# Decoder step on eight cores: VectorE runs one pair behind the matmuls in the stage between projection and recurrence, and its small preparations move into the projection

## The chip, the cores and the metric

The kernel is one program on the 8 cores of one Trainium2 chip. Each core has five engines with instruction queues of their own: TensorE (PE, matmuls; PEld, its weight loads), VectorE (DVE), ScalarE (ACT), GpSimd (POOL) and SyncE (SP), which here issues DMAs. They wait for each other by semaphores. The metric is device time in microseconds, from the first to the last instruction of the slowest core with what lies around that. A core's "span" is that core's own time.

## What is computed

One layer of a hybrid decoder, for a prompt of 512 tokens and 8 sample tokens; core c takes 64 prompt tokens and one sample. A combined projection of the normalised input gives receptance, key and value (r, k, v) of an RWKV-7 mixer, its low-rank inputs (decay, in-context rate, gate), and query, key and value of a differential attention. For the change only this part matters:

```python
w_log = -softplus(-(w0 + tanh(wd) @ w2)) - 0.5      # decay
a = sigmoid(a0 + ad @ a2)                           # in-context rate
kk = heads(k * k_k)
kk = kk * rsqrt(max(sum(kk * kk, -1), 1e-24))
k = k * (1 + (a - 1) * k_a)
k_past = cache_k[page_table]; v_past = cache_v[page_table]
o = diff_attend(q, [(k_past, v_past), (k, v)])      # the sample, over 2048 cached keys
```

After it come the recurrence over the tokens (8 chunks of 64), the output projection, cross-attention into 256 memory tokens, a SwiGLU feed-forward part and the last norm.

## The kernel before, in words

The program is a row of blocks with a barrier of all engines at the end of each. Three of them matter here.

**The projection** (lines 347 to 616) is a loop over 50 weight blocks of 1 MB, `for i in range(N_IN)`, written out for every engine. SP loads block i into one of three places (`Weights.load`, L221), ScalarE makes its high part (`hi`, L227), VectorE the low part (`lo`, L231), and TensorE does three products of it with the tokens (L607). VectorE then evacuates the result and mixes it with the token before (`shifted`, L429 to L442). ScalarE and VectorE make the parts of block i + 3 in turn i. TensorE's product of a block needs the evacuation of the last but one in its two pairs of banks. The attention of the prompt for eight heads runs inside blocks 17 to 28; its last output stands in bank 7 after block 28. At the end SP stores `p_last` (L277, semaphore `outs`).

**The stage that the change is about** (lines 616 to 848) works on eight pairs of heads, j = 0 to 7, each tile 128 x 514 (512 prompt tokens and the sample's two columns, in two spans of 258 and 256). For a pair:

- VectorE scales the keys, `kk` (`unscaled`, L795);
- ScalarE squares them, `kk_sq` (L751);
- TensorE sums the squares over a head, item "n" (L704), and does the low-rank products of the decay, "w", and of the rate, "a" (L709), each for both spans. The six items of a pair go round five PSUM banks, so an item waits until the one five before it has been read;
- VectorE reads the sums, bounded from below, into `kk_norm` (L815);
- ScalarE reads the products through sigmoids into `cum` and `iclr` (L759);
- VectorE makes the gain of the keys (L821), the keys (L823) and a running sum of the decays (L824).

The order on VectorE is written out by hand: in turn j it scales the keys of pair j + 1, reads the sums of pair j, waits for the rate of pair j, and does gain, key and scan of pair j. ScalarE's order in turn j: square of pair j + 1, then the four sigmoids of pair j.

Amid this the sample attends to its cached keys. GpSimd gathers 16 pages of keys and 16 of values, 512 KB each, into a ring of 16 places (L669), a value page when the key page in its place has been used. TensorE does the scores of pages 0 to 7 after the products of pair 3, and of pages 8 to 15 after those of pair 6: a "page round" of 64 matmuls (L685). VectorE copies a round's scores out of PSUM in four copies, after pair 4 and after pair 7 (L833). Then come the maximum (L784), the exponential on ScalarE (L763), the weights on TensorE (L723), the values (L733) and, beside these, the norms' inverse roots on ScalarE (L766, L768).

Ahead of the pair loop VectorE has a list: copies of the sample's key and value (L798), of the attention's output (L799), page numbers to row numbers (L802, L803), and the sample's query in 16 copies of one column each (L805, L808). ScalarE begins with the tanh (L745), SP with the load of the low-rank weights, `lora_up`, 512 KB (L656), and GpSimd with the load of the page list (L661), the clearing of the page weights (L662), a wait for `outs` and one for the row numbers.

**The recurrence** starts behind the barrier: SP loads the memory tokens (L916), ScalarE begins with L957. The weights of the later part are loaded only from a block behind the recurrence on.

Of the kernel before, what the change touches and what calls it, by code (L numbers as in the profile page):

```python
# [17 lines left out]
SEQ = 512  # L18
# [3 lines left out]
RW = D // 2  # L22
# [215 lines left out]
def decoder_kernel(nc, w, vec, con, mask, xt, xtok, g_fin, memt, kc, vc, mkc, mvc, s0, pages, w2a2, g2,  # L238
                   kv_o, y_o, wkv_p, wkv_s, shift, mk_o, mv_o):
    with ExitStack() as stack:  # L240
# [56 lines left out]
        W = Weights(nc, sem, "in", w, 0, N_IN, [early, room, room], 3, 3)  # L297
        maskb = room("key_mask", [128, SEQ])
        ex = room("exps", [128, SEQ])
        vtok = room("v_tok", [128, 4, 128])  # L300
        wT = early("weights_T", [128, 4, CH])
# [46 lines left out]
        with nc.Block() as block:  # L348
            @block.sync
            def _(sp):  # L350
# [18 lines left out]
            def _(pool):  # L369
                add_squares(pool, 1)  # L370

            @block.scalar
            def _(act):
# [31 lines left out]
                for i in range(N_IN):  # L405
# [8 lines left out]
                    if i + 3 < N_IN:  # L414
                        W.hi(act, i + 3)

            @block.vector
            def _(dve):
# [58 lines left out]

                dve.memset(p_row[:, 0:2], 0.0).then_inc(p_zero, 1)
# [23 lines left out]
                for i in range(N_IN):  # L502
# [6 lines left out]
                    if i + 3 < N_IN:  # L509
                        W.lo(dve, i + 3)  # L510

            @block.tensor
            def _(pe):
# [96 lines left out]
                for i in range(N_IN):  # L610
# [6 lines left out]
        ids = room("page_rows", [128, PAGES], i32)  # L617
        ids_f = room("page_rows_f", [128, PAGES])
        ids_raw = room("page_ids", [128, PAGES], i32)
        scol = room("sample_cols", [128, 8])  # L620
        sc = room("sample_scores", [16, PAST + 1])
        qz = room("sample_q", [128, HEADS, 16])
# [8 lines left out]
        wl2 = room("lora_up", [128, RW])  # L631
        kcr, vcr = kc.rearrange("a p n -> (a p) n"), vc.rearrange("a p n -> (a p) n")

        lora_in, ids_in = sem("lora_in"), sem("ids_in")
# [9 lines left out]
        A = Steps(sem("prep_act"), ["tanh", "sq0"] + [y for j in range(RT) for y in [f"sq{j + 1}"] * (j + 1 < RT) + [f"w{j}0", f"w{j}1", f"a{j}0", f"a{j}1"]]  # L644
                  + ["gd", "es", "ln", "rt", "o4"])
        V_ = Steps(sem("prep_dve"), ["kk0", "kvs", "yd", "idf", "ids", "qz0", "qz1", "qz2"]
                   + [y for j in range(RT) for y in [f"kk{j + 1}"] * (j + 1 < RT) + [f"nr{j}0", f"nr{j}1", f"ka{j}", f"k{j}", f"cum{j}"] + ["snew"] * (j == 0)
                      + ([f"sc{COPIED_AFTER[j]}{g}" for g in G4] if j in COPIED_AFTER else [])]
# [1361 lines left out]
```

## Time and profile before

| | us |
|---|---|
| median of 3 runs | 1576.82 |
| profiled execution | 1573.6 |
| span of its slowest core (core 3) | 1571.8 |
| spans of the cores | 1553.1 to 1571.8 |
| busy in the span: PE / DVE / ACT / POOL | 1442.6 / 949.5 / 721.5 / 103.0 |

The page describes core 3. Busy times are averages over stages of different kinds: the projection (to about 494 us) and the later part (from about 780 us) are matmuls with weights streamed in, the recurrence between about 588 and 776 us is a chain of small matmuls; the stage of the change lies between 497 and 588 us. In a row of the order of time stand start and length in microseconds, engine, line, operation, tiles and shapes; "x4" means four instructions in a row; in brackets the idle time of the engine before it and what ended that. Queues of DMA issues are SPq and POOLq.

### The profile page before, as it was taken

The numbers are of one execution on the slowest core, as the hardware profiler recorded it, in microseconds if no ns is written. First come the engines' busy times: TensorE is split into PE (matmuls) and PEld (weight loads), VectorE is DVE, ScalarE is ACT, GpSimd is POOL, SyncE is SP. The second block draws the span as 40 slices with busy tenths as digits, with TensorE's granted clock in tenths as the row PEclk, the third lists the DMA queues.
The fourth block names the chain that finished last, engine by engine and source line by source line (L and its number), as shares of the span: only waits on it lengthen the run. The fifth ranks groups of instructions, "written<-read, shape, count | busy, mean of one in ns | idle before, by whom it ended". The sixth has DMA issues, their size and how long they took to land.

```text
span 1571.8 us, 26862 instructions; the slowest of 8 cores (1553.1 to 1571.8 us)
## 1 busy us (share of the span) xinstructions
PE 1442.6 (92%) x11928; PEld 1109.1 (71%) x11928; DVE 949.5 (60%) x1035; ACT 721.5 (46%) x682; POOL 103.0 (7%) x110
## 2 busy tenths in 40 slices
PE   5899999999998768999899999998989999998996
PEld 4799999999997337888798877764545555454543
DVE  5543333444444547777686555574778878787775
ACT  5433222212121344555464445354567666666664
POOL 0100000000002422344100000000000000000000
PEclk9999999999998768999999999999989999999998
DMA  8234212433332831000178686689999999999992
GB/s 252 96 134 161 81 58 78 122 122 121 126 128 78 272 107 63 3 4 3 36 265 276 243 276 234 215 285 292 320 343 342 339 343 339 340 341 342 340 340 105
DMA packets 52971, 312.97 MB, mean 199 GB/s; under 512 B 7268, under 2 KB 11508, under 8 KB 18678
## 3 DMA queue, kind: packets, MB, share of 16 engines
q1 hardware_dynamic: 48216, 294.47, 55.8%
q0 software_dynamic: 4640, 16.79, 3.4%
q8 instruction: 94, 1.54, 0.4%
q14 instruction: 21, 0.17, 0.0%
HBM read 305.42 MB, written 5.81 MB: 198 GB/s over the span
## 4 chain that ended last, share of the span: by engine, by line
PE 28%; DMA 16%; DVE 3%; ACT 3%; issue 1%; DVEq 0%; ACTq 0%
DMA post_raw<-w 16%; PE ps L1707 10%; PE ps L1770 6%; PE ps L1897 6%; PE ps L1785 5%; DVE post_low L231 2%; ACT post_high L227 2%; PE ps L1855 0%; PE ps L1838 0%; ACT q_tokens L1440 0%; ACT L1442 0%; PE ps L1730 0%; ACT act_hi L1435 0%; DVE q_tokens L1655 0%; DVE act_lo L1565 0%
## 5 line engine op out<-in xcount | busy, mean ns | idle before, releaser
L231 DVE TENSOR_TENSOR post_low<-post_raw,post_high 128x2048 fp32r<-128x2048 f32 x212 | 481.9, 2289 | 128.4 <-ACT post_high L227 127.6
L227 ACT ACTIVATE post_high<-post_raw 128x2048 fp32r<-128x2048 f32 x212 | 404.2, 1915 | 265.7 <-DMA post_raw<-w 152.7
L231 DVE TENSOR_TENSOR in_low<-in_raw,in_high 128x2048 fp32r<-128x2048 f32 x50 | 114.5, 2292 | 203.1 <-ACT in_high L227 202.9
L607 PE MATMUL ps<-h_hi,in_high 128*128 128x256 f32 (+2 forms) x1072 | 219.0, 285 | 15.8 <-DVE h_lo L484 15.6
L607 PE MATMUL ps<-h_hi,in_low 128*128 128x256 f32 (+2 forms) x1072 | 219.9, 285 | 0.0
L607 PE MATMUL ps<-h_lo,in_high 128*128 128x256 f32 (+2 forms) x1072 | 218.0, 284 | 0.0
L227 ACT ACTIVATE in_high<-in_raw 128x2048 fp32r<-128x2048 f32 x50 | 95.7, 1915 | 257.9 <-DMA in_raw<-w 257.9
L607 PEld LDWEIGHTS ps<-h_hi,in_high 128*128 128x128 f32 x1072 | 169.2, 191 | 18.6 <-DVE in_low L231 16.6
L607 PEld LDWEIGHTS ps<-h_hi,in_low 128*128 128x128 f32 x1072 | 167.1, 191 | 6.5 <-issue 6.5
L607 PEld LDWEIGHTS ps<-h_lo,in_high 128*128 128x128 f32 x1072 | 166.8, 191 | 0.0
L1897 PE MATMUL ps<-post_high,act_hi 128*65 128x512 f32 x352 | 99.7, 406 | 14.9 <-DVE post_low L231 12.9
L1897 PE MATMUL ps<-post_high,act_lo 128*65 128x512 f32 x352 | 97.2, 398 | 0.0
L1160 PE MATMUL ps<-inverse 64*64 64x64 f32 x2560 | 92.3, 222 | 4.6 <-ACT inverse L970 2.2
L1897 PE MATMUL ps<-post_low,act_hi 128*65 128x512 f32 x352 | 96.3, 395 | 0.0
L1160 PEld LDWEIGHTS ps<-inverse 64*64 64x64 f32 x2560 | 82.1, 135 | 14.0 <-ACT inverse L970 6.6
L1897 PEld LDWEIGHTS ps<-post_high,act_hi 128*65 128x65 f32 x352 | 44.2, 137 | 58.7 <-DVE post_low L231 24.2
L1770 PE MATMUL ps<-mem_hi,post_high 128*128 128x256 f32 x256 | 73.3, 286 | 1.8 <-DVE post_low L231 1.8
L1897 PEld LDWEIGHTS ps<-post_high,act_lo 128*65 128x65 f32 x352 | 48.4, 137 | 34.7 <-issue 1.6
L1770 PE MATMUL ps<-mem_lo,post_high 128*128 128x256 f32 x256 | 72.7, 284 | 0.0
L1770 PE MATMUL ps<-mem_hi,post_low 128*128 128x256 f32 x256 | 72.5, 283 | 0.0
L1897 PEld LDWEIGHTS ps<-post_low,act_hi 128*65 128x65 f32 x352 | 48.0, 136 | 34.2 <-issue 1.0
L1707 PE MATMUL ps<-post_high,hidden_hi 128*65 128x512 f32 x176 | 49.3, 402 | 8.1 <-DVE post_low L231 7.7
(313 smaller groups left out, 1959.0 us busy)
## 6 DMA issues: line engine op xcount, KB each, us to landing
post_raw<-w SPq DMA_DIRECT2D x212, 1024.0 KB, 24.7
in_raw<-w SPq DMA_DIRECT2D x50, 1024.0 KB, 5.0
k_v_lora<-xt SPq DMA_DIRECT2D x4, 1028.0 KB, 15.7
mem<-memt SPq DMA_DIRECT2D x1, 2048.0 KB, 11.5
mk_o<-mem_keys SPq DMA_DIRECT2D x1, 2048.0 KB
cached_mem_keys<-mkc SPq DMA_DIRECT2D x1, 2048.0 KB, 15.4
cached_mem_values<-mvc SPq DMA_DIRECT2D x1, 2048.0 KB, 22.2
mv_o<-mem_values SPq DMA_DIRECT2D x1, 2048.0 KB
```

Source lines behind the costliest of these rows:

```text
L227: act.activation(self.hi_of(i), self.raw_of(i), ACT.Copy).then_inc(self.hi_done, 1)
L231: dve.tensor_tensor(self.lo_of(i), self.raw_of(i), self.hi_of(i).bitcast(f32), ALU.subtract).then_inc(self.lo_done, 1)
L607: mm = pe.matmul(ps[:, 2 * (turn[i] % 2) + s, 0:m], wt[:, k * 128:k * 128 + 128], at[:, k, a:a + m], start=(n == 0), stop=(n == len(steps) ...
L1160: mm = pe.matmul(ps[rows, 4 * q + b, n * CH:n * CH + CH], sl[rows, left, j, :], sl[rows, right, j, :], start=True, stop=True)
L1707: mm = pe.matmul(ps[T, banks[n], :], at[:, k, 0:NTOK], wt[:, n * 512:n * 512 + 512], start=(first and y == 0), stop=(last_ and y == 2))
L1770: mm = pe.matmul(ps[:, mem_bank("mk", n), 0:MEM], wt[:, k * 128:k * 128 + 128], mem[:, k, :], start=(k == 0 and y == 0), stop=(k == KT - 1 ...
L1785: mm = pe.matmul(ps[:, mem_bank("mv", n // 4) + m, :], mem[:, 4 * (n % 4) + k, m * 128:m * 128 + 128], wt[:, k * 512:k * 512 + 512], start ...
L1897: mm = pe.matmul(ps[T, 2 * (n % 2) + c // 4, :], at[:, c % 4 * 4 + k, 0:NTOK], wt[:, k * 512:k * 512 + 512], start=(c % 4 == 0 and y == 0 ...
```

## The change

Seven preparations leave the stage. GpSimd loads the page list as its first instruction of the kernel. SP loads the low-rank weights after weight block 33, behind a wait for the attention's last output. ScalarE does the tanh after the high part of block 33, VectorE the whole list (`prepared`) after the low part of block 33. The small tiles lie in `y_mixed`, the low-rank weights where the attention's mask was.

In the stage, keys are scaled two pairs ahead. Turn t of VectorE reads the sums of pair t, scales pair t + 2 and does gain, key and scan of pair t - 1; the scores are copied by ScalarE, at the end of its turns 4 and 7. GpSimd waits for `outs` alone before it gathers and clears the page weights after the sixteenth gather. TensorE's waits for the list go.

```diff
+        PREPARED_AT, PREPARED = 30, ["kvs", "yd", "idf", "ids", "qz0", "qz1", "qz2"]
...
                     W.load(sp, i)
+                    if i == PREPARED_AT + 3:
+                        sp.wait_ge(P.sem, P.at(f"o{HEADS - 1}"))
+                        sp.dma_start(wl2[:, :], w2a2).then_inc(lora_in, 16)
...
             def _(pool):
+                pool.dma_start(ids_raw[:, :], pages.to_broadcast([128, PAGES])).then_inc(ids_in, 16)
                 add_squares(pool, 1)
...
                         W.hi(act, i + 3)
+                    if i == PREPARED_AT:
+                        act.wait_ge(SH.sem, SH.at(f"ps.{3 * RT}"))
+                        act.activation(lora[AA, :], lora[AA, :], ACT.Tanh).then_inc(tanh_done, 1)
...
+                def prepared():
+
+                    def made(ins, name):
+                        ins.then_inc(PR.next(name), 1)
+                        dve.wait_ge(PR.sem, PR.at(name))
+                    made(dve.tensor_copy(kv_s[:, :, :], kvf[:, :, SEQ:TOK]), "kvs")
+                    dve.wait_ge(P.sem, P.at(f"o{HEADS - 1}"))
+                    made(dve.tensor_copy(yf[:, HEADS:2 * HEADS, 0:CH], ps[:, 7, :].rearrange("p (a b) -> p a b", a=HEADS)), "yd")
+                    dve.wait_ge(ids_in, 16)
+                    made(dve.tensor_copy(ids_f[:, :], ids_raw[:, :]), "idf")
+                    made(dve.tensor_scalar(ids[:, :], ids_f[:, :], float(PAGE), C("row"), ALU.mult, ALU.add), "ids")
+                    made(dve.memset(qz[:, :, :], 0.0), "qz0")
+                    for c, rows in enumerate((AA, BB)):
+                        for h in range(HEADS):
+                            ins = dve.tensor_copy(qz[rows, h, 2 * h + c:2 * h + c + 1], q_own[rows, h, CH:CH + 1])
+                        made(ins, f"qz{c + 1}")
...
                         W.lo(dve, i + 3)
+                    if i == PREPARED_AT:
+                        prepared()
...
-                sp.dma_start(wl2[:, :], w2a2).then_inc(lora_in, 16)
                 sp.wait_ge(outs, n_outs[0])
...
-                pool.dma_start(ids_raw[:, :], pages.to_broadcast([128, PAGES])).then_inc(ids_in, 16)
-                pool.memset(ws[:, :, :], 0.0).then_inc(ws_zeroed, 1)
                 pool.wait_ge(outs, n_outs[0])
-                pool.wait_ge(V_.sem, V_.at("ids"))
...
+                    if n == SLOTS - 1:
+                        pool.memset(ws[:, :, :], 0.0).then_inc(ws_zeroed, 1)
...
-                    if m_ == 2:
-                        pe.wait_ge(V_.sem, V_.at("yd"))
...
-                        pe.wait_ge(V_.sem, V_.at("qz2"))
...
-                act.activation(lora[AA, :], lora[AA, :], ACT.Tanh).then_inc(A.next("tanh"), 1)
...
+                    if j in COPIED_AFTER:
+                        r = COPIED_AFTER[j]
+                        act.wait_ge(P.sem, P.at(f"sp{r}"))
+                        for g in G4:
+                            at = (8 * r + 2 * g) * PAGE
+                            act.activation(sc[:, at:at + 2 * PAGE], ps[32 * g:32 * g + 16, r, 0:2 * PAGE], ACT.Copy)\
+                               .then_inc(A.next(f"sc{r}{g}"), 1)
...
                 unscaled(0)
...
+                unscaled(1)
+                for step_ in range(RT + 1):
+                    if step_ < RT:
+                        for s, (a, m) in enumerate(SPANS):
+                            dve.wait_ge(P.sem, P.at(f"n{step_}{s}"))
+                            step(dve.tensor_scalar(nr[:, step_, a:a + m], ps[:, ITEM_BANKS[items.index((step_, "n", s)) % NB], 0:m], 1e-24, None,
+                                                   ALU.max), f"nr{step_}{s}")
+                    if step_ + 2 < RT:
+                        unscaled(step_ + 2)
+                    if step_ == 0:
+                        continue
+                    j = step_ - 1
                     dve.wait_ge(A.sem, A.at(f"a{j}1"))
```

## Rows read from the trace of the kernel before

**Rows 1.** The cores: span and mean granted TensorE clock; median of a die.

```profile
core 3: 1571.8 us, clock 0.963
...
die 1 (median of its cores): 1559.5 us, clock 0.964
```

**Rows 2.** Stretches, core 3: length, busy us of each engine, granted clock, DMA share, GB/s.

```profile
497.50:515.00 17.50, 14.17 (x49) 8.36 (x50) 10.09 (x35) 6.88 (x13) 11.25 (x12) 0.51 0.68 209
```

**Rows 3.** Order of time, core 3, start of the stage: start, length, engine, line.

```profile
497.55 0.49 DVE L795 TENSOR_SCALAR kk<-k_v_lora,vt 128x514 f32<-128x514 f32 x1 [0.33 <-PEq L348]
...
498.76 2.08 PE L704 MATMUL ps<-kk_sq,cn 128*128 128x258 f32 x4 [4.03 <-ACT kk_sq L751]
...
502.62 1.01 POOL L669 DMA_INDIRECT page_ring<-kc,page_rows  x1 [3.29 <-DVE sample_q L808]
...
503.15 0.74 DVE L795 TENSOR_SCALAR kk<-k_v_lora,vt 128x514 f32<-128x514 f32 x1
```

**Rows 4.** Order of time, core 6, one undisturbed pair.

```profile
513.98 0.46 DVE L795 TENSOR_SCALAR kk<-k_v_lora,vt 128x514 f32<-128x514 f32 x1
...
514.36 0.75 DVE L815 TENSOR_SCALAR kk_norm<-ps 128x258 f32<-128x258 f32 x2
...
514.48 0.63 ACT L751 ACTIVATE kk_sq<-kk 128x514 f32<-128x514 f32 x1 [2.80 <-DVE kk L795]
...
516.61 0.49 DVE L821 TENSOR_SCALAR key_gain<-iclr,vt 128x514 f32<-128x514 f32 x1 [1.49 <-ACT iclr L759]
...
517.74 1.22 DVE L824 TENSOR_TENSOR_SCAN cum<-cn,cum 128x514 f32<-128x514 f32 x1
...
518.88 0.47 DVE L795 TENSOR_SCALAR kk<-k_v_lora,vt 128x514 f32<-128x514 f32 x1
```

**Rows 5.** Order of time, low-rank products and page rounds: cores 3, 6, 6, 3.

```profile
507.94 2.08 PE L709 MATMUL ps<-k_v_lora,lora_up 64*128 64x258 f32 x6
...
526.69 1.15 PE L709 MATMUL ps<-k_v_lora,lora_up 64*128 64x258 f32 x8
...
539.76 3.65 PE L685 MATMUL ps<-page_ring,sample_q 128*16 128x256 f32 x64
...
548.05 5.82 PE L685 MATMUL ps<-page_ring,sample_q 128*16 128x256 f32 x64
```

**Rows 6.** Order of time, core 3, ScalarE amid the loop.

```profile
518.82 0.47 ACT L759 ACTIVATE cum<-ps,vt 128x256 f32<-128x256 f32 x1 [1.74 <-PE ps L704]
...
521.02 0.48 ACT L759 ACTIVATE iclr<-ps,vt 128x258 f32<-128x258 f32 x1 [1.72 <-PE ps L709]
```

**Rows 7.** Page gathers: duration least, median, most (core 3); landing (core 6); sixteenth issue (core 3).

```profile
L669 POOL DMA_INDIRECT page_ring<-kc,page_rows x16: 933/937/1867, 502.6 to 522.2; - x16
...
DMA to landing us min/median/max: 4.4/7.1/9.0
...
522.19 0.94 POOL L669 DMA_INDIRECT page_ring<-kc,page_rows  x1 [0.27 <-issue]
```

**Rows 8.** Order of time, core 3, after the last pair.

```profile
554.54 0.85 DVE L815 TENSOR_SCALAR kk_norm<-ps 128x258 f32<-128x258 f32 x2 [3.51 <-PE ps L704]
...
556.41 0.83 ACT L759 ACTIVATE iclr<-ps,vt 128x258 f32<-128x258 f32 x2
...
559.59 1.74 DVE L833 COPY sample_scores<-ps 16x256 f32<-16x256 f32 x4
...
561.37 2.27 DVE L784 TENSOR_REDUCE sample_cols<-sample_scores 16x1 f32<-16x2049 f32 x1
...
588.44 0.63 ACT L957 ACTIVATE decay<-cum 128x512 f32<-128x512 f32 x1 [3.52 <-PEq L653]
```

**Rows 9.** Core 3, amid the projection: VectorE, ScalarE; then the low-rank weights' load.

```profile
345.91 2.29 DVE L231 TENSOR_TENSOR in_low<-in_raw,in_high 128x2048 fp32r<-128x2048 f32 x1 [4.33 <-ACT in_high L227]
...
343.96 1.92 ACT L227 ACTIVATE in_high<-in_raw 128x2048 fp32r<-128x2048 f32 x1 [7.62 <-DMA in_raw<-w]
...
lora_up<-w2a SPq DMA_DIRECT2D x1, 512.0 KB, 3.1
```

More of the change, by code:

```diff
@@ L297, in decoder_kernel @@
         W = Weights(nc, sem, "in", w, 0, N_IN, [early, room, room], 3, 3)
+        ex = room("exps", [128, SEQ])
+        lora_up_at = room.at
         maskb = room("key_mask", [128, SEQ])
-        ex = room("exps", [128, SEQ])
         vtok = room("v_tok", [128, 4, 128])
+        over_mixed = Room(nc, yf_at)
+        ids = over_mixed("page_rows", [128, PAGES], i32)
+        ids_f = over_mixed("page_rows_f", [128, PAGES])
+        ids_raw = over_mixed("page_ids", [128, PAGES], i32)
+        qz = over_mixed("sample_q", [128, HEADS, 16])
+        assert over_mixed.at <= yf_at + HEADS * OWN * 4
+        wl2 = nc.alloc_sbuf_tensor_at("lora_up", [128, RW], f32, offset=lora_up_at)
+        lora_in, ids_in = sem("lora_in"), sem("ids_in")
+        PREPARED_AT, PREPARED = 30, ["kvs", "yd", "idf", "ids", "qz0", "qz1", "qz2"]
+        PR, tanh_done = Steps(sem("sample_prepared"), PREPARED), sem("tanh_done")
         wT = early("weights_T", [128, 4, CH])
@@ L643, in decoder_kernel @@
                   + ["snew"] * (j == 0) + ([f"sp{ROUND_AFTER[j]}"] if j in ROUND_AFTER else [])] + ["ws", "wn", "pv", "ot"])
-        A = Steps(sem("prep_act"), ["tanh", "sq0"] + [y for j in range(RT) for y in [f"sq{j + 1}"] * (j + 1 < RT) + [f"w{j}0", f"w{j}1", f"a{j}0", f"a{j}1"]]
+        A = Steps(sem("prep_act"), ["sq0"] + [y for j in range(RT) for y in [f"sq{j + 1}"] * (j + 1 < RT) + [f"w{j}0", f"w{j}1", f"a{j}0", f"a{j}1"]
+                                                     + ([f"sc{COPIED_AFTER[j]}{g}" for g in G4] if j in COPIED_AFTER else [])]
                   + ["gd", "es", "ln", "rt", "o4"])
-        V_ = Steps(sem("prep_dve"), ["kk0", "kvs", "yd", "idf", "ids", "qz0", "qz1", "qz2"]
-                   + [y for j in range(RT) for y in [f"kk{j + 1}"] * (j + 1 < RT) + [f"nr{j}0", f"nr{j}1", f"ka{j}", f"k{j}", f"cum{j}"] + ["snew"] * (j == 0)
-                      + ([f"sc{COPIED_AFTER[j]}{g}" for g in G4] if j in COPIED_AFTER else [])]
+        V_ = Steps(sem("prep_dve"), ["kk0", "kk1"]
+                   + [y for j in range(RT + 1) for y in [f"nr{j}0", f"nr{j}1"] * (j < RT) + [f"kk{j + 2}"] * (j + 2 < RT)
+                      + [f"ka{j - 1}", f"k{j - 1}", f"cum{j - 1}"] * (j > 0) + ["snew"] * (j == 1)]
                    + ["smax", "sneg", "sinv", "sscl", "sscl2", "comb", "comb_n"]
@@ L782, in softmax @@
                     r16 = slice(0, 16)
-                    dve.wait_ge(V_.sem, V_.at("sc13"))
+                    dve.wait_ge(A.sem, A.at("sc13"))
                     did(dve.reduce_max(scol[r16, 0:1], sc[:, :], AX.X), "smax")
@@ L797, in _ @@
                 unscaled(0)
-                did(dve.tensor_copy(kv_s[:, :, :], kvf[:, :, SEQ:TOK]), "kvs")
-                did(dve.tensor_copy(yf[:, HEADS:2 * HEADS, 0:CH], ps[:, 7, :].rearrange("p (a b) -> p a b", a=HEADS)), "yd")
-                dve.wait_ge(ids_in, 16)
-                did(dve.tensor_copy(ids_f[:, :], ids_raw[:, :]), "idf")
-                step(dve.tensor_scalar(ids[:, :], ids_f[:, :], float(PAGE), C("row"), ALU.mult, ALU.add), "ids")
-                did(dve.memset(qz[:, :, :], 0.0), "qz0")
-                for c, rows in enumerate((AA, BB)):
-                    for h in range(HEADS):
-                        ins = dve.tensor_copy(qz[rows, h, 2 * h + c:2 * h + c + 1], q_own[rows, h, CH:CH + 1])
-                    step(ins, f"qz{c + 1}")
-                for j in range(RT):
-                    if j + 1 < RT:
-                        unscaled(j + 1)
-                    for s, (a, m) in enumerate(SPANS):
-                        dve.wait_ge(P.sem, P.at(f"n{j}{s}"))
-                        step(dve.tensor_scalar(nr[:, j, a:a + m], ps[:, ITEM_BANKS[items.index((j, "n", s)) % NB], 0:m], 1e-24, None, ALU.max),
-                             f"nr{j}{s}")
+                unscaled(1)
[10 more added lines that the diff above has]
+                    j = step_ - 1
                     dve.wait_ge(A.sem, A.at(f"a{j}1"))
```

13 lines of the change are left out of this document (1 added, 12 removed).

## The prediction

> **What bounds the kernel now.** I read the cores first, then the busy time by stretch, then the order of time inside the stage that the change touches, then who waits for whom.
>
> The view of the cores says whose time counts: core 3, 1571.8 us from first to last instruction, while the other die's median is 1559.5 [rows 1]. The profiled execution took 1573.6 us, so 1.8 us lie around the span; the median of the runs shown, 1576.82, is 3.2 us above it. I make the sum against 1573.6 and add the 3.2 at the end.
>
> The stage between projection and recurrence runs on core 3 from 497.55 (VectorE's first instruction) to 588.44 (ScalarE's first instruction of the recurrence): 90.9 us [rows 3, 8]. In its first 17.5 us TensorE's granted clock is 0.51 of full speed, so nearly all of it at 1.2 GHz [rows 2]. No engine is busy throughout: it is a chain that goes from engine to engine, and two places in it are long.
>
> *The start.* VectorE scales the keys of the first pair at 497.55 and those of the second only at 503.15, 5.1 us after the first are done [rows 3]: in between stand the copies, the page rows and the sample query that the change moves. TensorE has begun at 498.76; the first page gather leaves at 502.62 [rows 3].
>
> *The pair loop.* On core 6, where nothing disturbs it, one pair takes 4.90 us (scaling at 513.98, the next at 518.88), and ScalarE's square has just sat idle 2.80 us for VectorE's scaled keys [rows 4]. The cycle is: scaled keys, square, sigmoids on ScalarE, then gain, key and scan on VectorE, and only then the next pair's keys. VectorE's own work in that period is 0.38 (keys to norm) + 0.75 (two norms) + 1.13 (gain start to scan start) + 1.14 (scan start to next keys) = 3.4 us [rows 4]; the other 1.5 us it waits.
>
> **The change part by part.**
>
> *The loop's order.* Keys are scaled two pairs ahead and gain, key and scan run one pair behind, so the ring above is opened; what is late next is the busier of VectorE, 3.4 us a pair, and TensorE. TensorE's pair is norms plus low-rank products: at 1.2 GHz 2.08 + 2.08 = about 4.1 us, at 2.4 GHz 1.15 for the eight products and as much for the norms, 2.3 us [rows 3, 5]. (At 1.2 GHz six of the eight products took 2.08; at 2.4 GHz all eight ran as pairs in the time of four, so I take 2.08 for the eight when nothing holds the last two.) So a pair costs 4.1 us at the low clock, where TensorE is the bound, and 3.4 at the high one, where VectorE is, against 4.9 now. ScalarE, with a square of 0.63 and four sigmoids at 0.83 the two [rows 4, 8], has 2.3 us of work a pair and bounds neither.
>
> *The start.* With the list gone, keys 2 follow keys 1 at once; the 5.1 us are no longer between them. The norm products start where they do now, 1.3 us into the stage, because keys 1 and the first square still precede them. Tanh stood beside the scaling of keys 1 and is worth nothing. The page list, the low-rank weights' load and the waits of TensorE for them go as well; the weights' load took 3.1 us and landed about when it was first used, so it too is worth nothing here.
>
> *Where the list goes.* VectorE does it after the low part of block 33. Its next low part there waits 4.33 us for ScalarE, and ScalarE has sat 7.62 us before for weights from HBM [rows 9]; the evacuation of block 31 that stands behind the list is needed by the product of block 34. The list is at most 5.1 us, its wait for the page list included, and that wait is long over. So nothing on the path; if the cover fails, up to 5.1 us of waiting matmuls. The load of 512 KB goes past the weights of block 33 and ahead of those of block 34 in SP's queue: 3.1 us [rows 9] in a gap of the same 7.62; nothing, or 3.1 without the gap. The page list's DMA goes ahead of GpSimd's sums of squares at the kernel's start, which wait for data anyway: nothing, at worst its issue time, under 1 us.
>
> *The gathers.* They need no VectorE any more, only the end of the last store: they can leave between 0.6 and 2 us into the stage, now 5.1 [rows 3]. GpSimd needs 19.6 us to issue sixteen (502.62 to 522.19), and a gather lands 4.4 to 9.0 us after its issue, median 7.1 [rows 3, 7]. So page 8 is there at about 1.3 + 9.1 + 7.1 = 17.5 us and page 16 at 1.3 + 19.6 + 9.0 = 29.9. Clearing the page weights now stands behind the sixteenth gather; its half microsecond is hidden, as the weights are used some 25 us later.
>
> *First page round.* TensorE is ready at 1.3 + 4 x 4.1 = 17.7 us if the clock stays low, level with the pages. A round took 3.65 us on core 6 (high clock) and 5.82 on core 3 (low for most of it) [rows 5]; I take 4.7. End: 22.4.
>
> *Three pairs, second round.* Between 3 x 3.4 and 3 x 4.1; I take 11.3, so 33.7, later than page 16. Round: 38.4. ScalarE now has four score copies after pair 4; two activations of 258 columns took 0.83 us [rows 8], so four copies cost about 1.7 us, ahead of the square of pair 6, which TensorE needs a pair later.
>
> *After the last pair.* Today the second round ends at 548.05 + 5.82 = 553.87 and the stage 34.6 us later. Row by row: the last norms are out at 555.39, the maximum of the scores starts at 561.37, with VectorE's score copies (from 559.59) right ahead of it [rows 8]. After the change VectorE holds gain, key and scan of pairs 6 and 7 behind the last norms, 1.13 + 1.14 and 1.13 + 1.22 = 4.6 us, so the maximum starts at 560.0: 1.4 us earlier, not the whole 1.8 of the copies. ScalarE's copies follow its last sigmoid (557.24) and end by 559, beside this. The rest, 34.6 - 1.4 = 33.2, is as now; the last value pages are released by the second round as today and land before they are used. End of the stage: 38.4 + 33.2 = 71.6 us, against 90.9.
>
> *What core 3 adds.* 5.2 us of today's 90.9 are three stops of 1.74 us on ScalarE between sigmoids of one pair, 518.82 and 521.02 being two of them [rows 6], while TensorE waits behind it; the cause is not in the trace and cores of the other die show none. Nothing in the change addresses it. From both sides: it goes (0) or stays whole (5.2). I let it stay, as the nearest row is this core's own: 71.6 + 5.2 = 76.8, a gain of 14.1 us.
>
> *What follows* starts from this stage's barrier, so the gain moves the end by as much. Sum: 1573.6 - 14.1 = 1559.5 in the profiled execution; + 3.2 = 1562.7 as a median. The other die is 12 us ahead now [rows 1] and gains too, so it does not become the last. Its own range: at the low clock all along the stage ends at 17.7 + 5.82 + 12.3 + 5.82 + 33.2 + 5.2 = 80.0, a gain of 10.9, 1565.9; with the stops gone, 1557.5.
>
> **Rules weighed.** The row shows that a gather holds GpSimd 933 ns at the shortest and 1867 at the longest [rows 7]. The Trainium skill, SBUF — State Buffer, sections "SBUF: two separate sides" and "Who interferes with whom", says that VectorE in a two-port mode locks GpSimd out of their common port, so that descriptors of GpSimd's DMAs are written late. By that rule a denser VectorE delays the pages; the trace agrees as far as the spread goes. The second is with the first rival.
>
> **The rivals.**
>
> *The full clock.* TensorE is fed more closely, and after its first stretch stays at 2.4 GHz. For it: it was at 1.2 GHz behind a stop of 4 us and core 6's second page round, matmul on matmul, ran in 3.65 us [rows 2, 3, 5]. Then pages bound the rounds: first 17.5 + 3.65, three pairs 10.2, second at 31.4 + 3.65, + 33.2 = 68.2, and with the stops absorbed in ScalarE's slack the gain is 22.7: 1554. The Trainium skill, TensorE: Matmul & The Clock Gate, section "Part 1: The HAM clock gate", has it that activity releases the throttle; by that rule this rival is the outcome, 1554. Against it: VectorE's 3.4 us leave TensorE a third idle.
>
> *Pages late.* If each gather held GpSimd 1867 ns, sixteen would leave 16 x 0.93 = 15 us later, page 16 would come at 45, 11 us behind TensorE: gain 3, 1574; half of that delay costs 3.7, 1566.4. Against it: only single gathers are that long now.
>
> *The loop stays at its period.* VectorE's norms of the next pair now stand ahead of this pair's gain, and if the wait only changes its name, the pair stays at 4.9. Left are the start, 5.1, the 1.7 us of copies amid the loop and the 1.4: 8.2, 1568.6. Against it: the 3.4 of VectorE's own work.
>
> *Slower: the projection breaks.* The list and the load hold the matmuls of blocks 33 and 34: 5.1 + 3.1, and TensorE falls to 1.2 GHz as after the stop at the projection's end, where 17.5 us ran at half speed [rows 2], 8.6 lost: 16.8 in all against 14.1, so 1579.5. It decides from a stop of 5.5 us on. Against it: the idle times of [rows 9].
>
> **How the numbers follow.** Forecast 0.60; full clock 0.12; pages late 0.07; loop unchanged 0.16; slower 0.05. Time 1562.7. The range takes in the forecast's own 1557.5 to 1566, the loop's 1568.6 and, with some 2 us of doubt on either end, most of the full clock: 1552 to 1571. A measurement of this kernel tells about 2% (32 us) from no change; no case reaches 1545 or 1608, so faster 0.02, same 0.97, slower 0.01.
>
> **What would show it.** Right: the second scaling of keys half a microsecond after the first; gathers within 2 us of the stage's start; the pair period at 3.4 to 4.1; ScalarE's square no longer idle for the scaled keys; the maximum right behind the last scan; stage 68 to 80 us on the slowest core; matmuls of blocks 33 to 35 without a gap. Wrong: a period near 4.9, page rounds waiting on gathers for more than 3 us, a pause in the projection, or a stage shorter by what a later one gives back.

## The result, and the profile after

The changed kernel took 1570.63 us (median of 11 runs, 1569.06 to 1631.01), the kernel before beside it 1582.34 (11 runs); the ratio is 0.9944, with a 95% interval of 0.9928 to 0.996. Some executions of either kernel ran slow, with one die at a lower granted clock; the ratios, and the medians in the table of the experiments, leave them out, while the expectations quote medians with them. By the ratio the change saves 8.8 us where 14.1 were forecast. The time lies inside the range, but 7.9 us above the forecast of 1562.7: the size was wrong. The profiled execution took 1571.03 us.

The cores of the changed kernel (span, granted clock), to set beside [rows 1]:

```profile
core 0: 1569.2 us, clock 0.964
...
core 3: 1564.6 us, clock 0.968
...
die 0 (median of its cores): 1564.2 us, clock 0.965
...
die 1 (median of its cores): 1553.0 us, clock 0.968
```

The last core is now core 0, the other die is 11 us ahead. From here on "the stage" is the time from VectorE's first scaling of keys to ScalarE's first `decay`. On cores 0 to 3 it went from 85.0 to 90.9 us to 76.4 to 82.4, on cores 4 to 7 from 79.8 to 82.3 to 67.5 to 71.0: the change gave 12.0 us on one die and 8.7 on the other (means of four cores), and the die that gained less sets the time.

Where the rest stayed is seen in the order of time of core 3 (start, length, engine, line), beside [rows 3, 6]:

```profile
496.39 0.89 DVE L828 TENSOR_SCALAR kk<-k_v_lora,vt 128x514 f32<-128x514 f32 x2 [0.33 <-PEq L359]
...
497.15 1.01 POOL L698 DMA_INDIRECT page_ring<-kc,page_rows  x1 [450.72 <-SPq L686]
...
500.06 0.48 DVE L828 TENSOR_SCALAR kk<-k_v_lora,vt 128x514 f32<-128x514 f32 x1
...
502.15 2.04 PE L733 MATMUL ps<-kk_sq,cn 128*128 128x258 f32 x4
...
515.41 0.93 POOL L698 DMA_INDIRECT page_ring<-kc,page_rows  x1 [0.27 <-issue]
...
516.98 0.43 DVE L836 TENSOR_SCALAR kk_norm<-ps 128x258 f32<-128x258 f32 x1 [16.44 <-remote]
...
517.46 1.22 PE L738 MATMUL ps<-k_v_lora,lora_up 64*128 64x256 f32 x2 [12.21 <-issue]
...
520.67 0.84 ACT L785 ACTIVATE cum<-ps,vt 128x258 f32<-128x258 f32 x2 [17.21 <-remote]
...
578.78 0.63 ACT L976 ACTIVATE decay<-cum 128x512 f32<-128x512 f32 x1 [3.88 <-PEq L686]
```

The second keys follow the first at once (x2 in the first row), and the first gather leaves 0.76 us after them: both as forecast. TensorE's norms of the second pair run at 502.15 for 2.04 us. VectorE, which waits for them, starts at 516.98, 12.8 us after they end and after 16.44 us of idling; TensorE in turn waits for VectorE, and ScalarE takes up low-rank products at 520.67 that TensorE had done by 505.3. So a hand-over, the step in which one engine takes up what another has finished, comes late. "remote" and "issue" mean that nothing in the trace ended the wait; on this die that can also be a missing record, as its trace holds 7521 to 7586 updates of semaphores a core and that of the other die 7775 to 7777. All three engines stand while GpSimd goes on issuing gathers every 1.21 us, the sixteenth at 515.41. Three stops of 1.74 us have become one of some 13.

The same order on core 7, beside [rows 4, 5, 8]:

```profile
497.66 0.88 DVE L828 TENSOR_SCALAR kk<-k_v_lora,vt 128x514 f32<-128x514 f32 x2 [0.33 <-PEq L359]
...
505.75 0.54 DVE L828 TENSOR_SCALAR kk<-k_v_lora,vt 128x514 f32<-128x514 f32 x1
...
506.37 1.14 PE L733 MATMUL ps<-kk_sq,cn 128*128 128x258 f32 x4
...
508.51 0.74 DVE L836 TENSOR_SCALAR kk_norm<-ps 128x258 f32<-128x258 f32 x2
...
509.18 0.50 DVE L828 TENSOR_SCALAR kk<-k_v_lora,vt 128x514 f32<-128x514 f32 x1
...
512.50 0.48 DVE L828 TENSOR_SCALAR kk<-k_v_lora,vt 128x514 f32<-128x514 f32 x1
...
515.01 5.33 PE L716 MATMUL ps<-page_ring,sample_q 128*16 128x256 f32 x64 [2.00 <-DMA page_ring<-kc,page_rows]
...
529.03 3.65 PE L716 MATMUL ps<-page_ring,sample_q 128*16 128x256 f32 x64
...
537.53 1.25 DVE L849 TENSOR_TENSOR_SCAN cum<-cn,cum 128x514 f32<-128x514 f32 x1
...
538.70 2.25 DVE L817 TENSOR_REDUCE sample_cols<-sample_scores 16x1 f32<-16x2049 f32 x1
...
565.21 0.63 ACT L976 ACTIVATE decay<-cum 128x512 f32<-128x512 f32 x1 [3.38 <-PEq L686]
```

Here nothing stops. Keys are scaled at 505.75, 509.18 and 512.50: a pair takes 3.3 to 3.4 us, where it took 4.90. The first page round waits 2.00 us for a page and starts at 515.01, 17.35 us into the stage (on cores 4 to 6 it waits 5.48, 3.84 and 4.32 us); the second starts 31.4 us into it and waits for none. The maximum of the scores (538.70) starts right behind the last scan, and from the end of the second round (532.68) to `decay` it is 32.5 us.

Stretches of core 7 and then one of core 3 (length, busy time of PE, PEld, DVE, ACT and POOL, granted clock, DMA share, GB/s), beside [rows 2]:

```profile
497.60:505.00 7.40, 6.13 (x32) 4.05 (x32) 2.45 (x6) 4.65 (x8) 5.23 (x6) 0.55 0.57 181
...
505.00:515.00 10.00, 7.09 (x34) 4.09 (x33) 9.60 (x19) 6.69 (x15) 8.11 (x8) 0.99 0.98 333
...
504.00:521.00 17.00, 2.47 (x9) 1.18 (x8) 0.80 (x3) 0.33 (x1) 10.18 (x12) 0.60 1.01 319
```

On core 7 the clock is low for 7.4 us only and full in the pair loop behind it; the DMA engines are then busy 0.98 of the time. Core 3's stop has the same gathers at the same rate (1.01 and 319 GB/s) and next to no work.

Amid the projection (VectorE, ScalarE, the low-rank weights' load), beside [rows 9]:

```profile
335.64 0.17 DVE L501 COPY sample_kv<-keys_values 128x32 f32<-128x32 f32 x1
...
337.31 1.20 DVE L510 COPY sample_q<-q_own 64x1 f32<-64x1 f32 x16
...
344.84 2.29 DVE L231 TENSOR_TENSOR in_low<-in_raw,in_high 128x2048 fp32r<-128x2048 f32 x1 [3.84 <-ACT in_high L227]
...
342.89 1.91 ACT L227 ACTIVATE in_high<-in_raw 128x2048 fp32r<-128x2048 f32 x1 [8.98 <-DMA in_raw<-w]
...
lora_up<-w2a SPq DMA_DIRECT2D x1, 512.0 KB, 5.8
```

The list (its first and last row are shown) runs from 335.64 to 338.51 and VectorE's next low part still waits 3.84 us for ScalarE, which has waited 8.98 for weights. Between 320 and 420 us TensorE is busy for 99.7 us, before the change for 99.6. The step costs nothing, as forecast.

### The profile page after: what moved, and what is told of

It is laid out like the page before. It is cut to its first block, busy times and chain, and to the rows that moved or that the text cites. A ratio compares the mean times of both kernels' runs of the same rounds, so it can differ in the third digit from the quotient of the medians.

```text
span 1569.2 us, 26861 instructions; the slowest of 8 cores (1546.9 to 1569.2 us)
## 1 busy us (share of the span) xinstructions
PE 1445.4 (92%) x11928; PEld 1114.0 (71%) x11928; DVE 946.0 (60%) x1027; ACT 724.7 (46%) x690; POOL 103.7 (7%) x110
## 4 chain that ended last, share of the span: by engine, by line
PE 29%; DMA 16%; DVE 3%; ACT 3%; issue 1%; DVEq 0%; ACTq 0%
DMA post_raw<-w 16%; PE ps L1726 9%; PE ps L1916 7%; PE ps L1789 6%; PE ps L1804 5%; DVE post_low L231 2%; ACT post_high L227 1%; PE ps L1874 0%; PE ps L1857 0%; ACT q_tokens L1459 0%; PE ps L1749 0%; ACT L1461 0%; ACT act_hi L1454 0%; PE ps L1825 0%; DVE q_tokens L1674 0%
## 5 line engine op out<-in xcount | busy, mean ns | idle before, releaser
L1916 PE MATMUL ps<-post_high,act_hi 128*65 128x512 f32 x352 | 99.1, 403 | 17.6 <-DVE post_low L231 13.7
```

What stands on the lines that cost most here:

```text
L1916: mm = pe.matmul(ps[T, 2 * (n % 2) + c // 4, :], at[:, c % 4 * 4 + k, 0:NTOK], wt[:, k * 512:k * 512 + 512], start=(c % 4 == 0 and y == 0 ...
```

## The experiments

Two theories of the loss stood against each other: that the gathers of pages stop one die, and that part of the gain is given back later, since the stretch from the first streamed weights to the end took 792.1 us after and 786.7 before (means of the eight cores). A third, that the loop had kept its period, was already against [rows 4] and the rows above.

| run | median us | ratio to the kernel before, 95% | stage, cores 0 to 3 | cores 4 to 7 |
|---|---|---|---|---|
| e1 pad | 1591.76 | 1.0117 (1.0046 to 1.0188) | 103.5 to 119.1 | 94.5 to 96.6 |
| e2 gathers late | 1563.45 | 0.9932 (0.9897 to 0.9968) | 78.9 to 83.7 | 78.3 to 81.2 |
| e3 plain, SyncE | 1552.85 | 0.9875 (0.9807 to 0.9943) | 67.7 to 70.7 | 68.5 to 71.8 |
| e4 old loop | 1569.99 | 0.9996 (0.9967 to 1.0025) | 84.3 to 91.8 | 75.9 to 77.2 |
| e5 the change again | 1562.71 | 0.9962 (0.9927 to 0.9996) | 67.9 to 70.7 | 75.3 to 82.0 |
| e6 four under way | 1555.66 | 0.9889 (0.9858 to 0.992) | 68.1 to 71.1 | 71.7 to 73.4 |
| e7 before, plain | 1568.53 | 0.9966 (0.9925 to 1.0006) | 81.8 to 84.4 | 79.3 to 84.1 |
| e9 two | 1568.62 | 0.9983 (0.9939 to 1.0027) | 82.9 to 85.2 | 85.1 to 87.3 |
| e10 six | 1560.68 | 0.9919 (0.9879 to 0.9959) | 69.6 to 71.5 | 71.7 to 82.8 |
| e11 eight | 1564.39 | 0.994 (0.9893 to 0.9987) | 68.3 to 69.7 | 77.3 to 84.4 |
| e12 before, four | 1566.06 | 0.995 (0.9918 to 0.9983) | 80.9 to 84.5 | 82.3 to 86.1 |
| e13 old loop, four | 1556.95 | 0.9893 (0.9791 to 0.9996) | 73.7 to 75.5 | 75.3 to 76.5 |
| e14 plain, GpSimd | 1552.0 | 0.9875 (0.9843 to 0.9906) | 66.2 to 70.7 | 67.2 to 70.9 |
| e15 five | 1554.86 | 0.9896 (0.9865 to 0.9926) | 69.4 to 75.8 | 67.4 to 70.9 |
| e16 near pages | 1570.43 | 0.9918 (0.9882 to 0.9953) | 67.6 to 71.8 | 76.7 to 82.0 |

The runs went to several chips in five calls, and the kernel before had medians of 1569.97 to 1580.78 in them: ratios are compared across calls, times within one (e1 to e4; e5, e6, e7, e9; e10 to e13; e14 and e15; e16). A stage length is that of one profiled execution.

**e1: is the gain given back?**

```diff
+                for i in range(PAD):        # PAD = 6
+                    did(dve.memset(nr[:, :, :], 0.0), f"pad{i}")
```

> The changed kernel with six clearings of a dead tile of 4112 columns at the end of VectorE's part of the stage, each waiting for the one before: the stage of every core becomes longer by P, some 13 to 26 us by the profile of this run, and nothing else changes. Theory one to one (what follows starts from the stage's barrier): the time rises above the changed kernel's 1570.6 by P. Theory given back (in the last 250 us the weights of all cores come from HBM at a rate that a shift changes): it rises by clearly less than P, by 0.6 P if the changed kernel's own loss, 5.5 of 12, is the rule. The start of the stage is untouched, so its profile also says whether cores 0 to 3 stop again for over 8 us about 7 us into the stage: if the stops are a habit of this program, yes on at least two of them; if they were an accident of one execution, no.

VectorE's clearings on core 7 (first and last of six):

```profile
563.95 3.48 DVE L870 MEMSET kk_norm<- 128x4112 f32 x1 [0.80 <-issue]
...
585.99 3.48 DVE L870 MEMSET kk_norm<- 128x4112 f32 x1 [0.92 <-DVE kk_norm L870]
```

Each costs 4.41 us with its wait, six 26.4. The time is 1.0117 of the kernel before, 18 us more; with the 6 to 9 us that the change saves (0.9962 in e5, 0.9944 above) the pad added 24 to 27. The interval of the ratio is 22 us wide, too wide to decide this alone; but the stretch from the first streamed weights to the end took 782.8 us here, with the stage 26 us longer or more on every core, and 784.9 in e5. So one to one holds, and the give-back falls. The stops were there again on cores 0 to 3.

**e2, e3, e4: the gathers.** e2 and e3 change where and how the key pages are fetched, e4 puts back VectorE's old loop.

```diff
 e2
                 pool.wait_ge(outs, n_outs[0])
+                pool.wait_ge(V_.sem, V_.at("ka0"))
 e3
+                for n in range(PAGES):
+                    sp.dma_start(ring[:, n, :], kcr[n * PAGE:(n + 1) * PAGE, :]).then_inc(key_in[n // 8], 16)
-                for n in range(2 * PAGES):
+                for n in range(PAGES, 2 * PAGES):
 e4
                 unscaled(0)
-                unscaled(1)
...
+                    if j + 1 < RT:
+                        unscaled(j + 1)
```

> The changed kernel, with GpSimd's first gather held until VectorE has done the gain of the first pair, some 6 us into the stage, about where it left before. Theory gathers (the sixteen gathers at full DMA rate beside the first pairs are what stops cores 0 to 3): the stops come some 5 us later, so the first pairs run undisturbed; the first page round ends 5 us later on cores 4 to 7 and the stage there is 72 to 76 us instead of 67 to 71. If early gathers make the stops longer than late ones, cores 0 to 3 gain what the others lose, and the time is within 3 us of 1570. Rival (the stops have nothing to do with the gathers): they stay at the same place, 7 us into the stage, and the time rises by 4 to 5 us.

> The changed kernel with the sixteen key pages loaded by plain DMAs of SyncE, page n from place n, instead of GpSimd's indirect ones: the list of pages is left out for the keys (for the values it stays). The same 8.4 MB come at the same time over another queue. Theory software queue (what stops cores 0 to 3 is the gathers' own queue with its descriptors): the stops of over 8 us vanish there, their stage falls to 68 to 72 us, and the time to 1560 to 1563. Rival traffic (8 MB at full rate is what stops them, by whatever queue): the stops stay, the stage of cores 0 to 3 stays at 76 to 83, and the time within 3 us of 1570.

> The changed kernel with VectorE's loop in the order of before (keys one pair ahead, norms, then gain, key and scan of the same pair); the list in the projection, the early gathers and the score copies on ScalarE stay. My forecast: the pair period goes back to about 4.9 us, the second keys still follow the first within a microsecond, and the start, the copies and the tail keep 5.1 + 1.7 + 1.4 = 8.2 us of the gain; the stage of cores 4 to 7 is 72 to 76 us. Rival (the stage of the changed kernel is bound by the pages, 8.4 MB at about 335 GB/s, and no longer by the loop): the stage of cores 4 to 7 stays at 68 to 71 us, and the time within 2 us of the changed kernel's.

e3 was as the queue theory had it, and better: no core stops, and the time is 17.6 us below the kernel before. So 8.4 MB at full rate stop nothing by themselves. e2: the gathers left at 8.7 to 9.9 us, later than meant, the first pairs ran undisturbed on every core, and then all waited for pages (first round at 27.0 to 29.5 us); the two dies come out alike, as there is hardly any loop left for the gathers to disturb. No long stop came, neither later nor at the old place, so neither of the two expectations held. e4 is as slow as the kernel before, although it starts its gathers 4 us earlier and its second keys 5: cores 4 to 7 gain 5 us of stage by that, and on cores 0 to 3 all of it is lost to longer stops (means 87.7 and 87.9). On core 6 it shows the loop alone, VectorE's keys of four pairs:

```profile
507.87 0.47 DVE L828 TENSOR_SCALAR kk<-k_v_lora,vt 128x514 f32<-128x514 f32 x1
...
512.81 0.52 DVE L828 TENSOR_SCALAR kk<-k_v_lora,vt 128x514 f32<-128x514 f32 x1
...
517.79 0.52 DVE L828 TENSOR_SCALAR kk<-k_v_lora,vt 128x514 f32<-128x514 f32 x1
...
522.74 0.46 DVE L828 TENSOR_SCALAR kk<-k_v_lora,vt 128x514 f32<-128x514 f32 x1
```

The period is back at 4.9, against 3.3.

**e5, e6, e7, e9: the change again, and a bound on the gathers under way.** A gather is under way from its issue until its page has landed.

```diff
 e6 (FLYING = 4), e9 (2), e10 (6), e11 (8), e15 (5)
                     if n >= SLOTS:
                         pool.wait_ge(P.sem, P.at(f"sp{(n - SLOTS) // 8}"))
+                    elif n >= FLYING:
+                        pool.wait_ge(page_in[n - FLYING], 16)
 e7: the kernel before with e3's loads, behind
+                sp.wait_ge(V_.sem, V_.at("ids"))
```

> The changed kernel itself, beside the others on the same chip (the kernel before ran there at 1570.6, not at 1576 to 1582). If its gain does not hang on the chip: 6 to 11 us below the kernel before, 1560 to 1565, with stops of over 8 us on at least two of cores 0 to 3, and the stretch from the first streamed weights to the end near 785 us as in the experiments on that chip; the 792 of its first profile then belonged to that execution and not to the change. If the stretch is 790 or more again, the change does lengthen it.

> The changed kernel, with each key page's gather issued only when the page four places before it has landed, so that four are under way at most (8 or more are now, by landings 8 to 12 us after issues 1.2 us apart). Theory backlog (what delays the engines' semaphores on cores 0 to 3 is the pile of gathers under way): the stops shrink to under 4 us in sum, the stage on cores 0 to 3 falls to 70 to 74 us, and the time to some 8 us below the changed kernel's. Rival (it is each gather's own work in GpSimd's queue, however many are under way): the stops are spread over as long a time, and the time is within 3 us of the changed kernel's. On cores 4 to 7 the pages come later by at most 3 us.

> The kernel before with the sixteen key pages loaded by plain DMAs of SyncE from fixed places, issued where the gathers are issued (after the page list); the list is left out for the keys only. It sizes what the stops of cores 0 to 3 cost the kernel before, and so what the change is worth where there are none. Theory of the forecast (the stops are 5 of the 91 us before): the stage of cores 0 to 3 falls to 80 to 83 us as on cores 4 to 7, and the time by 3 to 8 us to 1563 to 1567; the change without stops (e3, 1552.9) is then worth 10 to 14 us. Rival (the stops of before are hidden behind the late pages): the time stays within 2 us of 1570.6, and the change without stops is worth 16 to 18.

> As with four under way, but two. Theory backlog: the stops are gone altogether on cores 0 to 3; but two pages under way no longer fill the DMA engines (a page alone lands 4.4 us after its issue in the kernel before), so eight pages take about 18 to 20 us and sixteen 36 to 40, the second round comes at 37 to 41 us, and the stage is 75 to 79 us on all cores. Rival (each gather's own work): stops remain between the pairs.

e5: again one die stops and the other does not, but on this chip it is cores 4 to 7. The stretch after the stage took 784.9 us, so the 792.1 did not belong to the change; e16, in a call in which the kernel before ran at 1580.8, has 792.6.

e6 is the version that beats both kernels: 7 us below the change in the same call by the medians, 11.5 by the ratios. GpSimd and VectorE of its core 5, of the die that stops in e5; then the median landing on core 1 of e6 and on core 7 of the changed kernel, whose traces hold nearly all landings:

```profile
509.88 0.94 POOL L701 DMA_INDIRECT page_ring<-kc,page_rows  x1 [1.37 <-DMA page_ring<-kc,page_rows]
...
510.92 0.48 DVE L831 TENSOR_SCALAR kk<-k_v_lora,vt 128x514 f32<-128x514 f32 x1
...
514.29 0.50 DVE L831 TENSOR_SCALAR kk<-k_v_lora,vt 128x514 f32<-128x514 f32 x1
...
517.62 0.48 DVE L831 TENSOR_SCALAR kk<-k_v_lora,vt 128x514 f32<-128x514 f32 x1
...
526.09 0.94 POOL L701 DMA_INDIRECT page_ring<-kc,page_rows  x1 [2.42 <-DMA page_ring<-kc,page_rows]
...
page_ring<-kc,page_rows POOLq DMA_INDIRECT x16, 6.2
...
page_ring<-kc,page_rows POOLq DMA_INDIRECT x16, 7.8
```

GpSimd now waits for landings, at most 2.42 us, the pairs run at 3.3 to 3.4 us beside it, and a page lands after 6.2 us instead of 7.8. e9 (two) has no stops either, but its second page round starts only at 44.9 to 46.8 us, more than the 37 to 41 expected, and its stage is 83 to 87 us, not 75 to 79. e7's ratio puts it 5 us below the kernel before, inside the 3 to 8 that I had for the stops of before, but its interval includes no gain at all. By ratio (0.9966 to e3's 0.9875) the change without stops is worth 14 us, by the mean stage (82.5 to 70.0) 12.5.

**e10, e11, e15: the dose.**

> The changed kernel with at most six key pages under way instead of four. Theory backlog as a dose (the more pages under way, the later the engines' semaphores on one die): between the 1555.7 of four and the 1568.9 of the changed kernel, which has no bound; the disturbed die's stage at 70 to 78 us, with stops of 1 to 5 us there. Rival (a threshold near four pages, where the DMA engines are just full): stops as in the changed kernel, 76 to 82 us on one die. Rival (any bound will do, since it is the unbounded pile that hurts): as with four, 68 to 73 us on all cores.

> As with six, but eight, which is what the changed kernel has under way by its landings. Theory dose: 75 to 82 us of stage on one die, 67 to 71 on the other, the time within 4 us of the changed kernel's. Rival (any bound will do): 68 to 73 on all cores, and 1555 to 1558.

> The changed kernel with at most five key pages under way. With four no core stopped, with six one die did (72 to 83 us). If the stops begin with the pile, five lies between: 70 to 77 us on that die, 1555 to 1560. If it is a threshold at what fills the DMA engines, which four do, five is as six: 72 to 83 us and 1559 to 1562.

Six, core 7: VectorE's first late norm.

```profile
518.52 0.43 DVE L839 TENSOR_SCALAR kk_norm<-ps 128x258 f32<-128x258 f32 x1 [11.56 <-remote]
```

With five, one core of four is clearly longer (75.8 us, its neighbours 69.4 to 70.8); with six, three (76.2 to 82.8, the fourth 71.7); with eight, all four, as without a bound. So for the sixteen key pages the loss grows from above four on, in one profile for each bound and on three chips; by ratio five costs nothing yet.

The bound changes two things at once: how many gathers are under way, and how closely GpSimd issues them. The number alone does not decide, as the values show, which have no such bound in any run. On core 3 of e3, on the die that stops in e1 and e4, seven value gathers were issued before the first landed at 524.1 (by the packets of their queue), and VectorE's keys kept to 3.3 us (first and seventh issue; keys):

```profile
514.52 1.02 POOL L702 DMA_INDIRECT page_ring<-vc,page_rows  x1 [17.90 <-PE ps L717]
...
515.66 0.48 DVE L829 TENSOR_SCALAR kk<-k_v_lora,vt 128x514 f32<-128x514 f32 x1
...
518.97 0.48 DVE L829 TENSOR_SCALAR kk<-k_v_lora,vt 128x514 f32<-128x514 f32 x1
...
523.97 1.44 POOL L702 DMA_INDIRECT page_ring<-vc,page_rows  x1 [0.27 <-issue]
```

There GpSimd issues eight gathers in a row, not sixteen. No run holds the number and changes the run of issues.

**e12, e13: the parts without stops.** e12 is the kernel before, e13 is e4, both with the bound of four.

> The kernel before with at most four key pages under way. It shows whether the stops of before have the same cause. Theory backlog: the stage of the disturbed die falls from 85 to 91 us to 80 to 85, as on the other die, and the time to 1564 to 1569, as with plain DMAs (e7, 1568.6). The change without stops is then worth 10 to 13 us (against the 1555.7 of the paced changed kernel), and my 14.1 was for the loop and the start right to 1 to 4 us. Rival: the stops of before come from elsewhere (the page list, the denser start), and the time stays at 1570 to 1575.

> The changed kernel with at most four key pages under way and VectorE's loop in the order of before: the start (list, early gathers, copies on ScalarE) alone, without stops. My forecast has 8.2 us for the start, the copies and the tail, and the rest of the gain for the loop. On the undisturbed die of e4 the stage was 75.9 to 77.2 us against 79.8 to 82.3 in the kernel before and 67.5 to 71 in the changed one, so 5 and 7. Expected here: 75 to 79 us on all cores, and 1560 to 1565. Rival (with the gathers paced the pages are late, and the loop no longer counts): 70 to 74, and 1555 to 1558.

With four under way the old kernel takes 1566.06, the start alone brings it to 1556.95 (9.1 us, from three runs; below the 1560 expected), and the loop to e6's 1555.66 (1.3, from another call). By the stage it is 83.6, 75.3 and 70.9 us (means of the eight cores): 8.3 for the start, 4.4 for the loop. e13's interval reaches from 0.9791 to 0.9996, so the stage is the better guide to this split.

**e14, e16: queue, form or place?** "The queue" was my theory after e3; two runs put it to the test.

```diff
 e14
+                    if n < PAGES:
+                        pool.dma_start(ring[:, n, :], kcr[n * PAGE:(n + 1) * PAGE, :]).then_inc(page_in[n], 16)
+                    else:
                         pool.indirect_dma_start(...)
 e16
-                    made(dve.tensor_copy(ids_f[:, :], ids_raw[:, :]), "idf")
+                    for n in range(PAGES):
+                        ins = dve.memset(ids_f[:, n:n + 1], float(n))
+                    made(ins, "idf")
```

> The changed kernel with the sixteen key pages still issued by GpSimd, in the same place and without a bound, but as plain DMAs from fixed places; the page list is left out for the keys only. Plain DMAs of SyncE stopped nothing (e3). Theory queue (GpSimd's queue with its pile of pages is the cause, whatever the form of the DMA): stops on one die as in the changed kernel, its stage at 75 to 82 us, and the time 1563 to 1571. Rival (it is the indirect form, one address for each row): no stops, 67 to 72 us on all cores, and 1551 to 1556.

> The changed kernel with its indirect gathers, unbounded as they are, but with the numbers 0 to 15 in place of the core's list of pages, for keys and values: the pages are read from the same places as in the runs with plain DMAs (e3, e14), and what the list says is left out. Theory form (an indirect gather has one address for each row, and a pile of such gathers delays the semaphores of one die): stops as in the changed kernel, 75 to 82 us of stage on one die, 1562 to 1571. Rival (it is where the listed pages lie, and not the form): no stops, 67 to 72 us on all cores, and 1551 to 1556.

e14, core 1: the sixteen issues and two scalings of keys; then least, median and longest landing on core 4, whose trace holds all sixteen.

```profile
500.02 8.55 POOL L699 DMA_DIRECT2D page_ring<-kc  x16 [453.96 <-SPq L686]
...
510.82 0.47 DVE L831 TENSOR_SCALAR kk<-k_v_lora,vt 128x514 f32<-128x514 f32 x1
...
514.12 0.48 DVE L831 TENSOR_SCALAR kk<-k_v_lora,vt 128x514 f32<-128x514 f32 x1
...
DMA to landing us min/median/max: 5.0/14.4/22.7
```

GpSimd's own queue, with most of the sixteen pages under way at once (issued within 8.55 us, half of them landing after 14.4 or more), stops no core: the queue theory falls. e16, core 5: the same places with indirect gathers.

```profile
510.92 0.43 DVE L838 TENSOR_SCALAR kk_norm<-ps 128x258 f32<-128x258 f32 x1 [10.03 <-issue]
...
518.94 0.48 ACT L787 ACTIVATE cum<-ps,vt 128x258 f32<-128x258 f32 x1 [15.14 <-remote]
```

The stops are back, so it is neither the place of the pages nor the number of pages under way as such: it takes the indirect form. What of that form does it, no run separates; an indirect issue also holds GpSimd longer than a plain one (0.94 us against 0.53).

## Why the prediction held in most steps and failed in one

**Right.** The second keys at once (0.4 us on all cores); gathers at 0.8 to 1.5 us; the list, the load and the page numbers' DMA at no cost; the pair at 3.3 to 3.7 us on cores 4 to 7 from the fourth scaling of keys on (3.6 to 4.5 just before it); the tail of 33.2 us (32.5 to 33.5); the end moved by as much as the stage (e1). The stage without stops was forecast at 71.6 us and came to 67.5 to 71.0, mean 69.4. It lies between my forecast and the rival of the full clock (68.2), and for the rival's reason: TensorE was at 2.4 GHz in the pair loop (0.99 on core 7), not at the 1.2 GHz of my 4.1 us a pair, and on all four cores the first round waited for a page. On core 7 that rival's working has both rounds (17.5 and 31.4 us forecast, 17.35 and 31.4 measured); that my 71.6 came within some 2 us of the mean is in part luck.

**Wrong: "What core 3 adds".** I counted 5.2 us of stops, said that the cause was not in the trace and that nothing in the change addresses it, and carried them over. Three things were wrong in that step. The stops were mis-sized before: against the mean of cores 4 to 7 (81.4 us) core 3 lost 9.5, of which ScalarE's three stops were 5.2. They were not a constant: against 69.4 core 3 lost 13.0 after. And the change does address the cause, the wrong way round: it lets the gathers leave 4.3 us earlier, beside the first pairs, and a pair waits at every hand-over from engine to engine (e4 shows the longer stops with the early start alone). With 81.4 - 69.4 = 12.0 gained and 13.0 - 9.5 = 3.5 more lost to stops, the stage of core 3 gains 8.5 us; that only divides what the two profiles show, and the ratio has 8.8. The rows gave a hint: one die had the stops and the other had none while both gathered. I took the slowest core's row as the nearest one, and did not ask what ran beside it.

**The rivals.** "The loop stays at its period" came within 2 us of the measured time and was still wrong: the period fell by 1.5 us. "Pages late" holds in part: on cores 4 to 7 the first round waits 2.0 to 5.5 us for a page, on three of them more than the 3 us that the prediction named as a sign of being wrong. That a busy VectorE delays GpSimd, which was weighed there, fits the gathers (shortest, median and longest duration, first and last start; core 3 and core 7 of the changed kernel):

```profile
L698 POOL DMA_INDIRECT page_ring<-kc,page_rows x16: 933/937/1017, 497.2 to 515.4; - x16
...
L698 POOL DMA_INDIRECT page_ring<-kc,page_rows x16: 933/939/1872, 498.4 to 518.7; - x16
```

From the first to the sixteenth issue core 3, where VectorE stands, takes 18.2 us, and core 7, where it is busy, 20.3: 2 us, not the 15 of that rival. "Slower" did not come, as the projection has no new gap.

**What stays open.** Why indirect gathers delay the other engines' hand-overs, and why on one die alone, no run shows. In every profile with such stops that die is also the one whose trace lacks records: in the changed kernel the landings of three of sixteen key pages are complete on core 3, all sixteen on core 7. Records are missing there in e6 and e14 too, where nothing stops, but fewer. So the recording itself may have a part in the stops; all executions here come with recorded spans, and none can be set against one without. The Trainium skill, DMA: Bandwidth & Descriptors, section "SWDGE vs HWDGE vs iDMA", says that GpSimd writes the descriptors of its DMAs, direct and indirect, to rings in SBUF, and that SyncE's DMAs never touch these. By that alone e14 would stop cores as e16 does; it does not, so the rings as such do not explain it.

## What to carry to other kernels

A stop that only some cores show is not a constant to be carried through a sum: look for what runs beside it on those cores, and whether the change moves that. Bound the indirect gathers under way to as many as bring the pages no later, here four of 512 KB (two brought the second round 12 us later than four); without a bound an early start can take away what it brings (e4: second keys 5 us earlier, no gain). And judge a gain by die: here one die's 12.0 us were hidden behind the other's 8.7.

## What the runs showed of the hardware

- While sixteen indirect gathers of 512 KB were issued with no bound, one die's engines took up each other's results late (on core 3 of the changed kernel 12.8 us late). With at most four of the sixteen under way no stop of several us came, with five to eight it came on one to four cores of a die. Sixteen plain DMAs of the same size, from SyncE or GpSimd, delayed nothing, nor did eight indirect ones with up to seven under way (e3).
- Which die it is seems to go with the chip: cores 0 to 3 in the first pair of profiles and in e1, e4 and e15, cores 4 to 7 in e5, e10, e11 and e16; e10, e11 and e16 ran on one chip, in two calls. In each of these the same die's traces lack updates of semaphores.
- GpSimd issued a plain page in 0.53 us (8.55 for sixteen), an indirect one in 0.94 at the shortest and 1.21 from one to the next.
